# The expert query linear on x times its weight, with the norm's root as a scale per token

### What is the reference?

```python
def rms_norm_2(x, g):
    y = x * rsqrt(mean(x * x, axis=-1) + EPS)
    return y * g

# x: 256 tokens x 1024; h = rms_norm_2(x, norm_peer_g)
def peer_ffn(h, w_pq, subkeys, u, v):
    q = (h @ w_pq).reshape(b, s, 8, 2, 128)                      # 8 heads, 2 halves
    sub_scores = einsum('bshpc,pnc->bshpn', q, subkeys)          # 128 sub-keys a half
    top_s, top_i = top_k(sub_scores, 16)
    cand_s = top_s[..., 0, :, None] + top_s[..., 1, None, :]     # 16 x 16 candidates
    cand_i = top_i[..., 0, :, None] * 128 + top_i[..., 1, None, :]
    fin_s, fin_pos = top_k(cand_s, 16)
    expert_idx = take_along_axis(cand_i, fin_pos)
    gates = softmax(fin_s)
    act = gelu(einsum('chkd,cd->chk', u[expert_idx], h)) * gates
    return einsum('chk,chkd->cd', act, v[expert_idx])

out = rms_norm_2(x + peer_ffn(h, ...), final_norm_g)
```

### Which lines change?

All 8 tiles of the query linear run on x times the norm's weight, in two parts (HHX and HLX); T, its split and the products with the reciprocal root over 256 tokens are gone. The sums of squares are made per token, with tokens on the partitions, so that the root is one number for each partition (RT, 128 x 2). It enters as ScalarE's scale when the sub-key scores are copied, and as a scale in HTOK, which VectorE now makes of the turned x (XTOK), the root and the norm's weight, loaded twice as a row broadcast to 128 partitions. Only x is turned, in two sets of eight transposes in place of four. The output linear of the cross attention ("x_o") takes its input from EH and EL in place of HH and HL. VectorE's order of splits, searches and products around the first two heads is changed accordingly, and so are the waits of the first gathers.

```diff
@@ -81,7 +81,7 @@
         ("mix_a", 16, TILE, "ad"), ("mix_g", 8, TILE, "aa"), ("x_k1", 2, TILE, "aa"), ("x_v", 4, TILE, "aa"),
         ("mix_b", 4, TILE, "dd"),
         ("sc_out", 4, TILE, "dd"), ("cf_out", 4, TILE, "dd"), ("mix_out", 4, TILE, "dd"),
-        ("x_q", 4, TILE, "dd dd aa aa".split()), ("x_o", 4, TILE, "dd"), ("pq", 8, TILE, "dd dd aa aa aa aa aa aa".split())]
+        ("x_q", 4, TILE, "dd dd aa aa".split()), ("x_o", 4, TILE, "dd"), ("pq", 8, TILE, "aa")]
 
 
 def low_engine(name, t):
@@ -138,9 +138,9 @@
 N_TILES = len(TILE_UNIT)
 
 
-_SETS = ["n0", "n1", "attA", "n2", "n3", "n4", "n5", "attB", "n6", "n8", "cf", "attX", "n11"]
+_SETS = ["n0", "n1", "attA", "n2", "n3", "n4", "n5", "attB", "n6", "n8", "cf"]
 SET = {name: 8 * k for k, name in enumerate(_SETS)}
-ESET = {name: 8 * k for k, name in enumerate(["n9k", "c3", "merged", "n10"])}
+ESET = {name: 8 * k for k, name in enumerate(["n9k", "c3", "merged", "n10", "attX"])}
 
 RANK = {n: k for k, n in enumerate([0, 1, 2, 3, 5, 6, N_MEM, N_FINAL, N_MIX, N_XA, N_PEER])}
 
@@ -287,8 +287,7 @@
         HLX = three(place("HLX", HL_AT, EXT, F32R), DC)
         EHX = three(place("EHX", KS_AT, EXT, F32R), DC)
         ELX = three(place("ELX", VS_AT, EXT, F32R), DC)
-        ELW = three(place("ELW", WORK_AT + 4 * KF, EXT, F32R), DC)
-        RAWS = {2: (EHX, ELX), 3: (EHX, ELX), 6: (EHX, ELX), N_XA: (HHX, HLX), N_PEER: (EHX, ELW)}
+        RAWS = {2: (EHX, ELX), 3: (EHX, ELX), 6: (EHX, ELX), N_XA: (HHX, HLX), N_PEER: (HHX, HLX)}
 
         first = place("first", WORK_AT + 6 * KF, 4 * TILE)
         first_more = place("first_more", HH_AT, 2 * TILE)
@@ -595,8 +600,14 @@
             sp.dma_start(subk[:, :, :], a["subkT"]).then_inc(sub_loaded, 16)
             sp.dma_start(MEM, a["memT"]).then_inc(mem_loaded, 16)
             ffn("f11_in", "f11_out")
-            for name in ("x_k0", "mix_a", "mix_g", "x_k1", "x_v", "mix_b", "sc_out", "cf_out", "mix_out", "x_q", "x_o", "pq"):
+            for name in ("x_k0", "mix_a", "mix_g", "x_k1", "x_v", "mix_b", "sc_out", "cf_out", "mix_out", "x_q", "x_o"):
                 tiles(name)
+            tiles("pq", 0, 3)
+            sp.wait_ge(units_done, LIN["x_o"].unit_end)
+            for t in range(TT):
+                sp.dma_start(HTOK[:, t, :], a["norm_peer_row"].partition_broadcast(P).rearrange("q a n -> q (a n)")
+                             ).then_inc(gpeer_loaded, 16)
+            tiles("pq", 3, 5)
             sp.dma_start(gfin, a["final_norm_g"].partition_broadcast(P).rearrange("q a n -> q (a n)")).then_inc(gfin_loaded, 16)
             for t in range(TT):
                 for c in range(2):
@@ -702,9 +713,8 @@
             second_lows("merged", SG)
             presums(N_XA)
             second_lows("n10", T)
-            lows("attX", OT)
+            second_lows("attX", OT)
             presums(N_PEER)
-            lows("n11", T)
 
             pq = LIN["pq"]
 
@@ -713,11 +723,9 @@
                 if n % TK == 0:
                     pool.wait_ge(idx_ready, n // TK + 1)
                 if n == 1:
-                    pool.wait_ge(hl_ready, SET["n11"] + DC)
-                if n == 2:
+                    pool.wait_ge(el_ready, ESET["attX"] + DC)
+                if n == 3:
                     pool.wait_ge(tok_turned, 4)
-                if n == 3:
-                    pool.wait_ge(tok_turned, 8)
                 if n in (4, 5, 8):
 
                     pool.wait_ge(low["v"], LOW[pq.tile0 + {4: 5, 5: 6, 8: 7}[n]][1])
@@ -774,8 +782,8 @@
                 g = ln.tile0 + t
                 tile_wait(g, i)
                 w = wparts(g)
-                second = name in ("x_k0", "x_k1", "sc_out", "mix_out", "x_q")
-                src = (EH, EL) if second else (HH, HL)
+                second = name in ("x_k0", "x_k1", "sc_out", "mix_out", "x_q", "x_o")
+                src = (EH, EL) if second else [p_[:, :, 0:SEQ] for p_ in RAWS[N_PEER]] if name == "pq" else (HH, HL)
                 if new is not None and t == (RAW_TILES if raw else 0):
 
                     hi_sem, lo_sem, n0 = (eh_ready, el_ready, ESET[new]) if second else (hh_ready, hl_ready, SET[new])
@@ -1124,7 +1132,9 @@
                 e, n = FREE[LIN["pq"].chunk0 + 2 * h + 1]
                 pe.wait_ge(freed[e], n)
                 for t in range(TT):
-                    if 0 < h < 5:
+                    if h == 0:
+                        pe.wait_ge(token_root, 1)
+                    if 0 < h < 3:
                         pe.wait_ge(tok_ready, 2 * (h - 1) + t + 1)
                     elif h:
                         pe.wait_ge(s_ready, 2 * (h - 1) + t + 1)
@@ -1138,26 +1148,32 @@
             def tok_turns(j):
 
                 for half in range(2):
-                    src, t = (T, X)[j // 2], j % 2
+                    t = j
                     pe.wait_ge(s_ready, 2 * j + half + 1)
                     for c in range(4):
-                        last = turn(ps[:, SUBKEY_BANK[half], c * P:(c + 1) * P], src[:, 4 * half + c, t * P:(t + 1) * P],
+                        last = turn(ps[:, SUBKEY_BANK[half], c * P:(c + 1) * P], X[:, 4 * half + c, t * P:(t + 1) * P],
                                     ident[:, :])
                     last.then_inc(tok_turned, 1)
 
-            raw_tile("pq", 0, N_PEER, mid=lambda: norm_sum(N_PEER))
-            raw_tile("pq", 1, N_PEER)
-            head_scores(0)
-            tok_turns(0)
-            for t in range(2, 8):
-                feat_tile("pq", t, new="n11", raw=True, mid=(lambda: head_scores(t - 1)) if t > 2 else None)
-                if t == 2:
-                    head_scores(1)
-                if t < 5:
+            def token_sums():
+
+                ks = [k for k in range(DC) if not 0 < k < PRE]
+                pe.wait_ge(presum_ready, PRESUM[N_PEER])
+                pe.wait_ge(squares_ready, 8 * RANK[N_PEER] + DC)
+                for t in range(TT):
+                    for k in ks:
+                        last = mm(ps_token[:, t:t + 1], SQ[:, k, t * P:(t + 1) * P], ones[:, 0:1],
+                                  start=(k == ks[0]), stop=(k == ks[-1]))
+                last.then_inc(sumsq_ready, 1)
+
+            raw_tile("pq", 0, N_PEER, mid=token_sums)
+            for t in range(1, 8):
+                feat_tile("pq", t, mid=lambda: head_scores(t - 1))
+                if t <= TT:
                     tok_turns(t - 1)
             head_scores(7)
 
-            pe.wait_ge(tok_ready, 8)
+            pe.wait_ge(tok_ready, 4)
             pe.wait_ge(freed["a"], LIN["pq"].freed_a)
             for t in range(TT):
                 for c in range(2):
@@ -1402,7 +1418,7 @@
                         act.wait_ge(attn_ready, s + 1)
                     if kind == "X":
                         for k in range(4 * c, 4 * c + 4):
-                            f(HH[:, k, :], OT[:, k, :], ACT.Copy).then_inc(hh_ready, 1)
+                            f(EH[:, k, :], OT[:, k, :], ACT.Copy).then_inc(eh_ready, 1)
                     elif kind == "B":
                         f(HH[:, c, :], OT[:, c, :], ACT.Copy).then_inc(hh_ready, 1)
                     elif c % 2:
@@ -1624,37 +1640,31 @@
             attention("X")
             residual("x_o", N_PEER)
             split(LIN["pq"].tile0 + 2)
-            norm_root(N_PEER)
-            norm_high(N_PEER)
-            split(LIN["pq"].tile0 + 3)
+            act.wait_ge(sumsq_ready, RANK[N_PEER] + 1)
+            f(RT, ps_token, ACT.Sqrt, scale=1.0 / D, bias=eps[:, :]).then_inc(token_root, 1)
 
             def sub_copies(h):
 
                 for t in range(TT):
                     act.wait_ge(sub_scores, 2 * h + t + 1)
                     f(S[t][:, 2 * h:2 * h + 2, :].rearrange("p a n -> p (a n)"), ps[:, SUBKEY_BANK[t], 0:2 * NK],
-                      ACT.Copy).then_inc(s_ready, 1)
+                      ACT.Copy, scale=RT[:, t:t + 1]).then_inc(s_ready, 1)
 
             def tok_copies(j):
 
-                dst, t = (HTOK, XTOK)[j // 2], j % 2
                 for half in range(2):
                     act.wait_ge(tok_turned, 2 * j + half + 1)
-                    f(dst[:, t, half * 512:(half + 1) * 512], ps[:, SUBKEY_BANK[half], :], ACT.Copy).then_inc(tok_ready, 1)
-
-            sub_copies(0)
-            split(LIN["pq"].tile0 + 4)
-            tok_copies(0)
-            for t in range(2, 8):
-                if t > 2:
+                    f(XTOK[:, j, half * 512:(half + 1) * 512], ps[:, SUBKEY_BANK[half], :], ACT.Copy).then_inc(tok_ready, 1)
+
+            for t in range(8):
+                if t:
                     split(LIN["pq"].tile0 + t + 2)
+                    if t == 1:
+                        act.wait_ge(token_scale, 1)
+                    sub_copies(t - 1)
                 take("pq", 2 * t, QP[:, 2 * t, :])
-                if t > 2:
-                    sub_copies(t - 1)
                 take("pq", 2 * t + 1, QP[:, 2 * t + 1, :])
-                if t == 2:
-                    sub_copies(1)
-                if t < 5:
```

(30 more changed lines are left out.)

### What does the profiler show before the change?

One profiled execution on the slowest core, in us unless ns is written; L12 is line 12 of the kernel. 1 busy time (PEld: TensorE's weight loads), 2 busy tenths in 40 slices (PEclk: granted clock), 3 DMA queues, 4 the chain that ended last, 5 costly groups with the idle time before them and its releaser, 6 DMA issues.

```text
span 2204.8 us, 33666 instructions
## 1 busy us (share of the span) xinstructions
PE 1933.1 (88%) x12770; PEld 1636.5 (74%) x12770; DVE 1680.7 (76%) x2959; ACT 878.7 (40%) x1415; POOL 531.1 (24%) x467
## 2 busy tenths in 40 slices
PE   6999997999999999899999999989876676766766
PEld 6999995999999999699999999979622222222222
DVE  6876877887778768774569998648887787887765
ACT  3444446544454444654545444655321211212111
POOL 0110001211102110111120001423565544445441
PEclk7999996999999999899999999999998888888888
DMA  7878770577848777245444454424999999999996
GB/s 315 309 281 333 298 268 20 192 306 278 288 159 308 282 259 296 81 173 191 154 169 172 174 190 173 172 96 155 390 422 422 422 422 423 422 422 423 422 423 268
DMA packets 88358, 604.80 MB, mean 274 GB/s; under 512 B 9715, under 2 KB 11011, under 8 KB 21036
## 3 DMA queue, kind: packets, MB, share of 16 engines
q1 hardware_dynamic: 37276, 243.46, 30.6%
q0 software_dynamic: 37040, 270.57, 29.5%
q10 hardware_dynamic: 13920, 89.15, 10.4%
HBM read 599.96 MB, written 3.18 MB: 274 GB/s over the span
## 4 chain that ended last, share of the span: by engine, by line
PE 29%; DMA 21%; DVE 7%; ACT 2%; issue 1%; DVEq 0%; ACTq 0%; POOLq 0%
DMA row_pair<-in_peer_uv,mod_ring 21%; PE ps L760 20%; PE ps L1172 3%; PE ps L791 3%; DVE row_pair L2362 2%; DVE w_lo L1708 1%; DVE work L1775 1%; ACT w_hi L1194 1%; PE ps L868 0%; PE ps L986 0%; ACT diag L1675 0%; DVE work L2139 0%; PE ps L823 0%; PE ps L973 0%; DVE work L1963 0%
## 5 line engine op out<-in xcount | busy, mean ns | idle before, releaser
L1708 DVE TENSOR_TENSOR w_lo<-raw,w_hi 128x2048 fp32r<-128x2048 f32 (+1 forms) x248 | 525.5, 2121 | 219.9 <-ACT w_hi L1194 219.3
L1172 PE MATMUL ps<-row_pair,diag 128*128 128x512 f32 x768 | 429.9, 720 | 192.5 <-ACT diag L1675 192.5
L760 PE MATMUL ps<-HH,w_hi 128*128 128x256 f32 x2032 | 575.7, 283 | 1.0 <-DVE w_lo L1708 1.0
L760 PE MATMUL ps<-HL,w_hi 128*128 128x256 f32 x2032 | 571.4, 281 | 0.0
L760 PE MATMUL ps<-HH,w_lo 128*128 128x256 f32 x2032 | 569.1, 280 | 0.0
L1194 ACT ACTIVATE w_hi<-raw 128x2048 fp32r<-128x2048 f32 (+1 forms) x248 | 439.9, 1776 | 264.7 <-PE ps L760 219.8
L1172 PEld LDWEIGHTS ps<-row_pair,diag 128*128 128x128 f32 x768 | 171.2, 230 | 450.5 <-ACT diag L1675 244.3
L2362 DVE SCALAR_TENSOR_TENSOR row_pair<-row_pair,HTOK 128x1024 f32<-128x1024 f32 x256 | 313.7, 1226 | 131.5 <-DMA row_pair<-in_peer_uv,mod_ring 129.3
L733 POOL DMA_INDIRECT row_pair<-in_peer_uv,mod_ring x256 | 318.4, 1244 | 326.1 <-PE ps L1172 261.1
L760 PEld LDWEIGHTS ps<-HH,w_lo 128*128 128x128 f32 x2032 | 383.3, 189 | 0.0
L760 PEld LDWEIGHTS ps<-HL,w_hi 128*128 128x128 f32 x2032 | 382.9, 188 | 0.0
(11 more groups left out here) (311 smaller groups left out, 2926.0 us busy)
## 6 DMA issues: line engine op xcount, KB each, us to landing
raw<-in_f_in SPq DMA_DIRECT2D x88, 1024.0 KB, 4.9
mod_ring<-in_ada ACTq DMA_DIRECT2D x74, 1024.0 KB, 6.6
raw<-in_f_out SPq DMA_DIRECT2D x64, 704.0 KB, 5.0
raw<-in_mix_a SPq DMA_DIRECT2D x16, 1024.0 KB, 4.8
raw<-in_mix_g SPq DMA_DIRECT2D x8, 1024.0 KB, 4.8
raw<-in_pq SPq DMA_DIRECT2D x8, 1024.0 KB, 4.8
first<-in_ada ACTq DMA_DIRECT2D x4, 1024.0 KB, 11.0
raw<-in_a_q SPq DMA_DIRECT2D x4, 1024.0 KB, 7.9
```

What stands on the lines that cost most here:

```text
L760: ins = mm(out_, ops[1] if left else ops[0], ops[0] if left else ops[1], start=(first and k == k0 and n == 0), stop=(last and k == k1 - 1 ...
L1172: last = mm(ps[:, 2 * t + c, :], diag[:, d, :], row_v(k)[:, c * 512:(c + 1) * 512], start=False, stop=False)
L1708: v.tensor_tensor(slot(w_lo, g), slot(raw, g), f32(slot(w_hi, g)), ALU.subtract).then_inc(low["v"], 1)
```

### How fast was the old version?

| | |
|---|---|
| time, median of 3 runs | 2206.01 us (2204.38 to 2207.89) |
| profiled execution: its time, its span | 2206.66 us, 2204.8 us |
| TensorE matmul busy | 1933.1 us (88%) |
| VectorE busy | 1680.7 us (76%) |
| ScalarE busy | 878.7 us (40%) |
| GpSimd busy | 531.1 us (24%) |
| software DMA queue (the gathers) | 270.57 MB, 37040 packets |
| all DMA | 604.80 MB, mean 274 GB/s |
| row pairs gathered | 256, issued from 1537.7 to 2167.7 us |

### What happened to the run time?

Run time stayed within half a per cent, down by 0.28%.

The kernel takes 2198.50 us after the change (median of 12 runs, 2195.07 to 2202.51) against 2203.39 us before (median of 12 runs, 2199.12 to 2207.93). The ratio is 0.9972, with a 95% interval of 0.9964 to 0.9980, so 6.2 us (4.4 to 7.9) of 2203.39; the two medians alone lie 4.9 us apart, which is within that interval. The profiled execution has a span of 2194.4 us, where that of before had 2204.8 us.

The account below looks back on a forecast made before the run. The prediction took the queue of gather transfers to bound the kernel from about 1550 us to the end. Three pairs fetched earlier at 2.5 us each save 7.5 us, giving 2198.5 us, range 2193.5 to 2204.

Parts of the forecast that it names:

- Bound by the queue, and three pairs earlier at 2.5 us each: Gathers from about 1550 us to the end: pairs 3 to 5 can be fetched before 1549, saving 7.5 us.
- tile 0's end: Query linear: sums of squares done by 1511.85, at most 2.9 us follows, so tile 0 ends at 1513.3.
- The sums themselves: Sums of squares ahead of the query linear's tile 0, forecast to be done by 1511.85.
- The other term: Query linear after tile 0: seven tiles of 5.74, seven head scores of 0.89, two turn sets of 0.87: 48.2 us.
- The first gather: After the search of head 0, which moves about 10 us: first gather goes from 1537.65 to about 1527.
- Refilling also moves: Refilling of the gathers' queue, which needs the gates after the last scores, also moves by 8.2 us.
- The products for HTOK and the two broadcast loads lie in slack: Two new VectorE products for HTOK and two 512 KB loads, claimed to lie in slack.
- The strongest way to the other side: Broadcast loads ahead of weight tiles delay ScalarE's split, holding all tiles by 10 us: about 2209 us; slower given 0.05.
- the clock does not bind in that stage: From about 1550 us to the end, clock and matmul time are not binding; the transfers are.

### Why was the prediction right in its mechanism and a little large in its size?

The forecast was 2198.5 us, from a base of 2206.01 us and a gain of 7.5 us; the time is 2198.50 us, but beside a base that came out at 2203.39 us. The gain is 6.2 us (4.4 to 7.9); in a second set of runs the time went from 2204.46 to 2196.93 us, a ratio of 0.9964 (0.9949 to 0.9978). That the time agrees to the digit is luck of the base.

**The main cause.** Once the gathers run, the kernel is bound by the transfers of 256 row pairs of 1.06 MB: from 1700 to 2100 us they run at 422 GB/s with the DMA engines' share at 1.01, both before and after, and even the last dot product waits for its pair to land. Nothing later can win back a moment in which that queue is empty. Before the change the fourth gather went 42.1 us after the last addition that the cross attention makes to x, just ahead of the query linear; after it goes at 27.2. From 30 to 50 us after that addition the DMA engines were busy for 0.83 and 0.77 of their time before, and are for 1.01 and 1.00 after. Counted from that addition, the last dot product comes 7.6 us earlier (684.85 to 677.25, means of two traces each). With the fourth gather alone held back to 42.3 us, and the gates (the experts' softmax weights, without which no slot is used up and refilled) left as early as the change makes them (58.4), the last dot product is at 685.3 and the kernel takes 2204.13 us: the whole gain is gone.

The gathers can go earlier because TensorE's tiles do. Before, TensorE waited ahead of the first turns, as its timeline shows:

```profile
1524.73 1.97 PE L1144 MATMUL ps<-ident,work 128*128 128x128 f32 x8 [3.46 <-ACT work L1635]
```

It stood idle for 3.46 us, until ScalarE had copied the scores of head 0. That copy stood in ScalarE's order behind the split of the normalized x, which VectorE had finished only at 1522.2. In the 8 us behind that wait the granted clock was 0.82 of full speed on the mean, and these eight turns took 1.97 us and the tile behind them 6.18 us, where eight turns take 0.87 and a tile 5.70 us at full clock. Two more sets of eight turns, which the change drops, cost 1.74 us. These add up to 6.8 of the 6.9 us by which the last tile ends earlier.

**Bound by the queue, and three pairs earlier at 2.5 us each: right.** That made 7.5 us, and the traces show 7.6. In the 65 us from 15 to 80 us after that addition the queue of the gathers moved 17.66 MB before and 20.72 MB after, 2.9 pairs more, and 3.1 in the second pair of traces. The Trainium skill, page "DMA: Bandwidth & Descriptors", section "Bandwidth", has 425 GB/s for a transfer of 16 MB and 341 GB/s for one of 1 MB. The stream of gathers of 1.06 MB each runs at 422 GB/s in these traces, so a queue that always has the next transfer waiting agrees with the page's figure for the large one.

**The step that was mis-sized: tile 0's end.** The tiles were to end 8.2 us earlier, at 1561.5, from an end of tile 0 at 1513.3 that was read off the end of the sums of squares. In the trace tile 0 ends at 1509.04 with the last addition to x at 1502.19, so 6.85 us after it; in the times of the trace before that is 1514.9, 1.6 us later than was taken. The sums themselves were placed well (done 3.9 us after the addition), but the rest of tile 0 behind them took 3.0 us, the whole of the 2.9 that were named as the most, and only half of it was put into the sum. The other term was right: 48.2 us were forecast for seven tiles with scores and turns, and 1509.04 to 1556.93 is 47.9. So the last tile ended 6.9 us earlier (61.6 to 54.7 after the addition) and the gates 6.8 and 7.9 us earlier than in the two traces before. The first gather was also put too early, at 1527 in place of 1537.65; it moved by 8.1 us and not by 10.6 (29.6 to 21.5 after the addition). The sum did not use it.

**"Refilling also moves": right, but with less to spare than the words suggest.** The forecast's sum took the early gathers as what counts, with the refill of the slots, which needs the gates, as a condition that is met. The refill was forecast to move by 8.2 us, 0.7 more than the three pairs need; the gates moved by 7.4 us on the mean, so that both limits allow about the same, and the agreement of 7.6 with 7.5 has some luck in it. With the gates delayed by 9.5 us and all early gathers in place, the DMA share falls to 0.13 for 5 us, the last dot product comes 10.0 us later, and the kernel takes 2205.37 us. Early gathers without an early refill are worth nothing, as are early gates without early gathers. Both hang on TensorE's tiles: 56 added matmuls in tile 1, which left the first gather where it was and put the gates 6.7 us later, pushed the last dot product back by 6.25 us, to a time of 2203.12 us. The other 1.35 us of the 7.6 are not attributed.

**The products for HTOK and the two broadcast loads lie in slack: right, nearly.** VectorE makes HTOK in 2.47 us at 1541.61, before the first dot product (1544.12). The strongest way to the other side was that the two loads hold back a weight tile. A wait of that kind shows, at a harmless size, before this split of a weight tile in ScalarE's timeline of the kernel after:

```profile
1511.06 1.91 ACT L1210 ACTIVATE w_hi<-raw 128x2048 fp32r<-128x2048 f32 x1 [1.45 <-DMA raw<-in_pq]
1512.88 0.82 ACT L1650 ACTIVATE work<-ps,mod_ring 128x256 f32<-128x256 f32 x2
```

ScalarE waits 1.45 us for a tile's load and copies the scores of head 0 at 1512.88, when TensorE has just made them (1511.89 and 0.89). That the two loads caused the 1.45 us was not tried.

**What blurs the gain.** Two things of a few microseconds have nothing to do with the change. The work ahead of it, the same instructions in both kernels but for the buffer that one linear reads, brings the last addition to x anywhere from 1502.19 to 1508.03 us in eight traces: 1508.03 and 1504.13 in the kernel before, 1502.19 and 1507.44 in the kernel after. And the last 24 matmuls took 10.57, 12.26 or 13.47 us, depending on where the granted clock stood, as the last section shows. The prediction held that the clock does not bind in that stage; that is right up to this last group, where it moves the end by up to 2.9 us.

### What carries over to other kernels?

When a stage is bound by a queue of transfers to the end, count the transfers that the queue has been given at the moment from which it stays full, and look at both limits: when the first slots come free for filling, and when the first of them is released for refilling. In this kernel the gain needed both: with either of them put back to about its old value, nothing was left of it. When two traces are compared for a few microseconds, count from a mark just ahead of the change, or the chance differences upstream pass for an effect.

### What did the runs show of the hardware?

The end of the kernel depends on the phase of TensorE's clock. Timelines of TensorE, the last two groups of matmuls with the idle time before each; first the kernel before, with its busy times by window in the last group (the third value from the end is the granted clock):

```profile
2177.06 8.35 PE L1172 MATMUL ps<-row_pair,diag 128*128 128x512 f32 x12 [4.51 <-ACT diag L1675]
2186.94 10.57 PE L1172 MATMUL ps<-row_pair,diag 128*128 128x512 f32 x24 [1.53 <-ACT diag L1675]
...
2185.00:2190.00 5.00, 3.47 (x8) 1.44 (x8) 3.70 (x6) 1.19 (x4) 0.00 (x0) 1.00 0.06 26
```

and the kernel after, with the same view at the start of its last group:

```profile
2163.73 5.42 PE L1188 MATMUL ps<-row_pair,diag 128*128 128x512 f32 x12 [1.93 <-ACT diag L1685]
2173.65 13.47 PE L1188 MATMUL ps<-row_pair,diag 128*128 128x512 f32 x24 [4.50 <-ACT diag L1685]
...
2175.00:2180.00 5.00, 5.00 (x7) 1.88 (x6) 3.80 (x7) 0.99 (x4) 0.00 (x0) 0.55 0.05 20
```

After a group of 5.42 us TensorE sits idle for 4.50 us, the granted clock is 0.55 on the mean from 2175 to 2180 us, mostly the lower of its two levels (1.2 GHz), and the next group begins slowly; after a group of 8.35 us it sits idle for 1.53 us and the next group starts at a granted clock of 1.00 (2.4 GHz). Groups of 12 thus take 5.42 to 8.35 us in one and the same kernel, and which of them comes just before the end decides up to 2.9 us of it. The Trainium skill, page "TensorE: Matmul & The Clock Gate", section "HAM oscillation — how this bites in real kernels", tells of a matmul kernel whose bursts are shorter than its waits for transfers, so that each burst starts at the lower clock. These traces agree in part: the clock falls in waits for transfers, but this stage is bound by the transfers, so it is the last group where that costs time.
